# The feed-forward down projection of the last two token tiles, grouped over eight PSUM banks in place of four

### Which function is being tuned?

```python
x = layer_norm(ALPHA * x + (1 + gate_a) * hybrid_mixer(h, ...), ln1_g, ln1_b)
h = x * (1 + scale_f) + shift_f
gate, up = h @ w_ff_gate, h @ w_ff_up          # (..., 1024) @ (1024, 2816)
conv = causal_depthwise_conv3(gate, conv_w) + conv_b
y = (silu(conv) * up) @ w_down                 # (..., 2816) @ (2816, 1024)
x = layer_norm(ALPHA * x + (1 + gate_f) * y, ln2_g, ln2_b)
```

### What does the change do?

For t of 2 and 3 the two groups of four banks become one group of eight. Tiles 0 and 1 keep their four groups of two.

```diff
 FGROUPS = {t: ([[(0, 0), (1, 0)], [(0, 1), (1, 1)], [(2, 0), (3, 0)], [(2, 1), (3, 1)]] if t < 2 else
-               [[(0, 0), (0, 1), (1, 0), (1, 1)], [(2, 0), (2, 1), (3, 0), (3, 1)]]) for t in range(4)}
+               [[(j, hf) for j in range(4) for hf in range(2)]]) for t in range(4)}
```

### What did one profiled run look like?

How to read it: one execution, slowest core, us unless ns; L and a number is a source line. 1 busy time by engine, 2 the same in 40 slices (tenths; PEclk the granted TensorE clock), 3 DMA queues, 4 the chain that set the end, 5 groups by cost and what they waited for, 6 DMA issues and landing times.

```text
span 2521.8 us, 34858 instructions; the slowest of 8 cores (2485.6 to 2521.8 us)
## 1 busy us (share of the span) xinstructions
PE 1552.3 (62%) x9320; PEld 725.5 (29%) x9320; DVE 1351.3 (54%) x2644; ACT 1084.8 (43%) x1557; POOL 681.0 (27%) x535
## 2 busy tenths in 40 slices
PE   1587287643867438764444777855677837753973
PEld 1244133321433213332222333322333313311421
DVE  3235264652645636654236787655678437633843
ACT  0023154431755327643544696753788502300420
POOL 1100165453532324221003222022211034214213
PEclk9776587866978669876557898987899968996987
DMA  7441354224431355213000564433122533443443
GB/s 193 104 73 22 92 113 106 66 70 121 92 66 44 105 132 107 76 59 113 26 4 9 124 125 89 122 115 127 43 68 70 162 124 109 124 144 133 126 129 122
DMA packets 134688, 242.76 MB, mean 96 GB/s; under 512 B 26131, under 2 KB 36164, under 8 KB 132454
## 3 DMA queue, kind: packets, MB, share of 16 engines
q1 hardware_dynamic: 115222, 203.45, 26.4%
q0 software_dynamic: 19280, 37.10, 9.7%
HBM read 245.45 MB, written 32.15 MB: 110 GB/s over the span
## 4 chain that ended last, share of the span: by engine, by line
PE 32%; DVE 23%; DMA 14%; issue 14%; POOL 8%; ACT 6%; DVEq 1%; SPq 1%; ACTq 0%; POOLq 0%
PE PP L725 27%; POOL ARENA L1847 6%; DMA ARENA<-xt 5%; DVE OACC L1333 5%; DVE ARENA L1336 5%; DVE ARENA L1333 5%; PE PP L729 4%; DVE ARENA L1330 4%; DMA ARENA<-wd_s 3%; ACT ARENA L1145 2%; ACT ES L1145 2%; DMA VA<-w_ada 2%; POOL ARENA L1908 1%; ACT WT L1145 1%; ACT SP L1145 1%
## 5 line engine op out<-in xcount | busy, mean ns | idle before, releaser
L725 PE MATMUL PP<-ARENA 128*128 128x512 bf16 (+5 forms) x4408 | 1016.6, 384 | 311.0 <-POOL ARENA L1891 130.4
L1847 POOL TENSOR_TENSOR ARENA<-ARENA 128x512 f32<-128x512 f32 (+2 forms) x286 | 444.6, 1558 | 1184.8 <-ACT ARENA L1145 304.5
L725 PEld LDWEIGHTS PP<-ARENA 128*128 128x128 bf16 (+3 forms) x4408 | 421.0, 104 | 869.9 <-issue 555.2
L1145 ACT ACTIVATE ES<-PP 128x1024 f32<-128x1024 f32 (+3 forms) x320 | 285.4, 892 | 396.2 <-PE PP L729 201.6
L1145 ACT ACTIVATE WT<-PP 128x1024 bf16<-128x1024 f32 (+3 forms) x320 | 285.5, 892 | 93.3 <-PE PP L729 92.3
L1145 ACT ACTIVATE SP<-ES 128x1024 bf16<-128x1024 f32 (+3 forms) x320 | 296.6, 927 | 0.1
L1145 ACT ACTIVATE ARENA<-ARENA 128x512 f32<-128x512 f32 (+1 forms) x330 | 207.6, 629 | 153.9 <-DVE ARENA L1333 129.9
L1333 DVE TENSOR_TENSOR OACC<-OACC,FA 128x512 f32<-128x512 f32 (+3 forms) x304 | 221.1, 727 | 32.4 <-DVE FA L1330 1.1
L725 PE MATMUL PP<-QT,KT 64*128 64x512 bf16 (+3 forms) x640 | 130.2, 393 | 154.4 <-ACT WT L1145 152.5
L729 PE MATMUL PP<-SP,CBF 128*128 128x512 bf16 (+3 forms) x640 | 200.2, 399 | 8.0 <-ACT SP L1145 7.3
L1333 DVE TENSOR_TENSOR OACC<-OACC,PP 128x512 f32<-128x512 f32 (+3 forms) x304 | 183.5, 603 | 33.0 <-DVE OACC L1333 1.8
(11 more groups left out here) (99 smaller groups left out, 1284.1 us busy)
## 6 DMA issues: line engine op xcount, KB each, us to landing
ARENA<-wd_s SPq DMA_DIRECT2D x176, 256.0 KB, 3.0
ARENA<-xt SPq DMA_DIRECT2D x96, 256.0 KB, 2.7
ARENA<-wg_s SPq DMA_DIRECT2D x66, 256.0 KB, 2.6
ARENA<-wu_s SPq DMA_DIRECT2D x66, 256.0 KB, 2.7
ARENA<-w_ada SPq DMA_DIRECT2D x64, 256.0 KB, 2.9
ARENA<-wfm POOLq DMA_DIRECT2D x48, 256.0 KB, 5.1
ARENA<-wtm POOLq DMA_DIRECT2D x12, 1024.0 KB, 9.4
ARENA<-w_down SPq DMA_DIRECT2D x44, 256.0 KB, 3.2
```

What stands on the lines that cost most here:

```text
L725: return e.matmul(out, lhsT=lhsT, rhs=rhs, start=start, stop=stop)
L1145: return e.activation(out=out, in_=in_, func=func, bias=bias, scale=scale)
L1847: return e.tensor_tensor(out=out, in0=in0, in1=in1, op=op)
```

### How fast was the old version?

| what | value |
|---|---|
| time, median of 3 (lowest to highest) | 2520.31 us (2515.95 to 2521.15) |
| profiled execution: its time, and the span of its slowest core | 2523.43 us, 2521.8 us |
| spans of the 8 cores | 2485.6 to 2521.8 us |
| busy over the span: PE, DVE, ACT, POOL | 62%, 54%, 43%, 27% |
| 2200 to 2300 us: PE busy, granted clock, DMA | 43.92 of 100 us, 0.80, 170 GB/s |
| 2400 to 2522 us: PE busy, granted clock, DMA | 61.12 of 122 us, 0.83, 124 GB/s |

### What happened to the run time?

Change in run time: -1.2%.

The change made the kernel faster: 2489.09 us, median of four runs (2483.46 to 2492.95), against 2520.73 us, the median of four runs of the kernel before; the ratio is 0.9877, 95% interval 0.9851 to 0.9902. The medians lie 31.6 us apart. In some executions the cores of one die run at a lower granted clock and take longer; the times and ratios from here on leave those executions out.

What follows compares the result with a forecast made beforehand. TensorE waits for w_down in tiles 2 and 3's down projections, both on the path to the end. Savings of 19.9 and 21.8 us, less 4.7 a tile, net 15.2 + 17.1 = 32 us: 2488 us, 8 in 10 between 2480 and 2499.

Steps and rivals of the forecast that it cites:

- this mechanism: Tiles 2 and 3 down projections: a step's two loads, sent when the step two before is done, take 3.63 us, nearly hidden behind 3.47.
- Steps of about 3.55 us after the first sixteen matmuls, 41.7 us a projection: Down projections of tiles 2 and 3: 6.2 us for the first sixteen matmuls, then ten steps of 3.55 us, 41.7 us.
- The saving, 19.9 and 21.8 us a projection: Down projections: tile 2's 61.6 us and tile 3's 63.5 us each fall to 41.7 us.
- 4.7 us given back a tile: Projection's end: four more additions of 0.62 us, about 1 us covered, and more statistics with a short aggregate, 1.6 us each.
- Both tiles on the path to the end: Tiles 2 and 3: norm, stores and, for tile 2, next loads follow the projections, so net savings of 15.2 and 17.1 count.
- The way to the other side, a clock that stays at its first level through the denser pass (2541 us): Down projections: sixteen matmuls stay at 6.2 us, eleven times, 68 us; each tile loses about 10 us; chance of slower 0.02.

### Why was the prediction right?

The forecast was 2488 us, range 2480 to 2499; the time was 2489.09 us.

The main cause is the time from a step's end to the arrival of the weights that it asks for. In the kernel before, a step of the down projection was eight matmuls, 1.89 us, and the ring of buffers for w_down held two steps; a finished step's loads needed about 3.6 us until their matmuls could start, so TensorE waited for 17.7 of 61.6 us in tile 2 on the core that was read. The change puts sixteen matmuls, 3.47 us, on each pair of loads, and the waits fall to 1.9 of 43.7 us. As means of the eight cores and both tiles they fall from 19.0 to 1.7 us, which is 17.3 of the 20.4 us that a projection lost. The prediction had this mechanism: it let a step's loads go out when the step two before it was done, and set 3.63 us for them against the 3.47 us of the other step. That it is this round trip, and not the bytes, two runs show. With the two groups of four banks and every repeated load kept, and only the ring for these tiles deepened from four buffers to eight, the projection fell from a mean of 63.7 to 42.1 us and the kernel to 2474.34 us (ratio 0.9825). With the loads halved but only two buffers, so again two short steps in flight, the projection still took 54.4 us, 10.8 of them waits (means of the cores), and the kernel 2505.92 us (0.9945). So halving the bytes is neither needed nor enough. Nor is the single pass needed: two groups by column half, each weight loaded once and four steps in flight, ran the 176 matmuls without one wait in 40.8 us, and the kernel took 2478.52 us (0.9838).

The runs point to a part of the round trip that does not grow with the bytes. In the kernel before, where two loads of 256 KB go out at a time, one landed in a median of 2.9 us (171 GB/s through the projection); with column halves and two buffers, where they go out one at a time, it still took 2.7 us; and with eight buffers the loads of the kernel before moved at 227 GB/s. The Trainium skill, DMA: Bandwidth & Descriptors, section "Anatomy of one DMA — SWDGE (gpsimd) path", says that a transfer issued from GpSimd has a fixed part of about 2 us, most of it completion, beside the part that grows with its bytes. The loads here are issued by SyncE, and no run here splits the time of one, so the size of their fixed part is not shown.

Point by point:

- *Steps of about 3.55 us after the first sixteen matmuls, 41.7 us a projection.* Right within 2 us: 43.6 and 43.1 us are the means. The forecast allowed about 0.8 us of waits, ten times 0.08. On the core that was read they were 1.9 us: 3.56 us for the round trip against 3.47 us of matmuls leaves no slack, and four times the loads came 0.15 to 0.95 us late. The first sixteen matmuls, forecast at 6.2 us, took 6.38; the remaining 0.7 us of that core's 43.7 lies in the matmuls themselves, 7.07 us for 32 after a wait where 32 x 0.217 is 6.94.
- *The saving, 19.9 and 21.8 us a projection, read from one core.* Measured 19.6 and 21.2 us as means over the cores. That it came out so close is in part luck: the projections before were longer on average than on the core that was read (63.2 and 64.3 us against 61.6 and 63.5), those after were longer than forecast, and the two deviations cancel.
- *4.7 us given back a tile*, since the additions and statistics of the first group lose the second group's matmuls as cover. Measured 11.1 us against 6.3 from the last matmul to the norm's first GpSimd operation: 4.8 us. With two groups by column half the end was 9.6 us, so 1.5 us of it comes back.
- *Both tiles on the path to the end.* The stages save 14.8 and 16.4 us, 31.2 us together; the stretch between them kept its length (165.4 and 165.8 us), and the median fell by 31.6 us. Nothing was lost on the way.
- *The way to the other side, a clock that stays at its first level through the denser pass (2541 us).* It did not come: on the cores that were read the granted clock over tile 2's projection was 0.96 before and 0.94 after. On both, the first matmuls after about 10 us of idle time run at the first of the two levels, 1.2 GHz, and the rest at 2.4. On other cores it was the kernel before whose clock fell within a projection (told below), in seven of sixteen; after the change it fell in none.

### What carries over to other kernels?

A double buffer hides a transfer only if the work of one step is as long as the whole round trip from "buffer free" to "data usable". Here a row of short waits, one at each step, with the DMA engines far from full (a share of 0.55), was the mark of a ring that was too shallow. Give each load more work or put more steps in flight: the deeper ring gained 44 us by its ratio and the regrouping 31, mainly because a merged last pass also takes the cover from the additions and statistics behind it (4.8 us a tile). Ask of every pass that is merged what ran under its second half.

### What did the runs show of the hardware?

- Whether waits lowered the clock differed from core to core. In tile 2 of the kernel before, on core 5, eight matmuls took 1.89 us after every wait of 0.2 to 1.7 us, and the granted clock never left 1.0 after the first matmuls. In five others of the sixteen projections of before (eight cores, two tiles) it fell to 0.5 for a short time, in or within 1 us of a wait of 1.97 to 2.98 us. In one with waits of 3.09 and 2.21 us (core 2, tile 3) it did not fall. One fall, on core 4 in tile 2, where sixteen matmuls took 5.28 us; at the full clock they take 3.61:

```profile
2218.39 5.28 PE L725 MATMUL PP<-ARENA 128*128 128x512 bf16 x16 [2.12 <-DMA ARENA<-wd_s]
```

- On cores 6 and 7 the granted clock was 0.81, neither of its two levels, from about 2437 us to the end of tile 3's projection before, and eight matmuls took 2.26 us. No run here shows the cause.
- With more loads under way each took longer and all together moved faster: with eight buffers in place of four a load of 256 KB landed in a median of 4.3 us, against 2.9, while the rate rose from 171 to 227 GB/s.
